# Hybrid encoder layer on eight cores: memory projections in rounded passes, attention values stationary, output weights split earlier

## The chip, the cores and the metric

One Trainium2 chip, 8 cores, one program on all of them, each with its own window of tokens and no exchange between them. The metric is device time of the slowest core, in microseconds, as the median of several executions. TensorE is PE below (PEld its weight loads), VectorE is DVE, ScalarE is ACT, GpSimd is POOL, SyncE (SP) issues the DMAs.

## The reference, cut to what matters

A transformer layer over 1024 tokens of width 1024, fp32. Each core computes 128 output tokens and all that they need of the tokens ahead.

```python
proj = rms_norm(x, g_mix) @ w_in
y_a = gated_deltanet(...)              # 4 heads of 128, a scan over 16 chunks of 64 tokens
y_b = indexed_sparse_attention(...)    # top 256 of 1024 keys per query, 8 heads of 64
x = x + concat([y_a, y_b]) @ w_out
k, v = split(rms_norm(mem, g_mem) @ w_xkv)   # 256 memory tokens, 1024 x 1024 weights
x = x + softmax(q k^T) v @ w_xo              # 4 heads of 128
x = x + (silu(gate) * up) @ w_down           # d_ff 2816
```

In the sparse attention, for each head h: logits (128 queries x 1024 keys) plus a score that masks and places keys, exp, then probabilities times values, divided by the row's sum.

## The kernel before, in words

**The order.** `make_plan` (L124) writes one list of steps, and every engine walks it (`run`, L636) and does its own part of each step, in order. An engine's queue is thus fixed by the list; semaphores alone join the queues.

**Units of weights.** All weights stream through SBUF as 126 full units of 128 x 1024 fp32 (512 KB), issued by SP (`load`, L647) into raw buffers WR: a ring of RING = 3, then from the output weights on one of RAW_C = 10. For most units a "split" follows (`splits` in the plan): ACT copies WR rounded to fp32r into WS (L1344), DVE subtracts it from WR and writes the rounded rest (L1658). DVE's half waits for ACT's, and ACT's waits until PE has used the WS slot's last unit. `mm3` (L822 to L824) then multiplies two such pairs in three passes: low by high, high by low, high by high. WS has 3 slots up to the output projection and 6 behind it.

**The memory units** (`memory`, L1207) are the exception: no split, MT (the normalised, transposed memory, 128 x 8 x 256) and WR go into plain fp32 matmuls (L1217), 8 units x 2 tiles x 2, each in two records. `mem_tr` transposes M0 on PE (L1204), and ACT copies the four banks to MT.

**The stages around it.** First, ahead of 200 us, the threshold of the top 256 keys is found in 32 "rounds", each an ACT pass over the scores (L1455) and three tiny DVE steps, one waiting for the other. Between them stand the transposes of the keys (`k_tr`, PE L935, ACT L1402) and the copies of the values out of PSUM (`v_out`). In the next stage the GDN chunk matrices of batches 0 and 1 are inverted (`prep`: PE "tri" L1047, 32 records; "y" steps copied by ACT, "z" steps by DVE L1887 and a transpose L1889), beside the query units g0 to g3, whose `conv`, `silu` and taps run on ACT and DVE; `q_stats` (PE L1015) needs the last of them.

From 350 us batches 2 and 3 are inverted, and with their steps alternate the scan's steps for chunks 0 to 7 and one half of a memory unit each (`mem_half` for the first tile, `unit_mem` for the second). A chunk of the scan is: ks (PE L1112) -> u (DVE L1897) -> v (PE L1126) -> vn (ACT) -> s (PE L1133) -> S (DVE L1908) -> the next ks. POOL makes the gates of batches 2 and 3 (L783, L791) ahead of that. `mem_v` and `mem_k` take the projections out; `mem_k` is a chain ACT square, DVE sum, ACT root, DVE reciprocal, DVE product.

From 434 us a loop joins chunks 8 to 15 with heads 0 to 7:

```python
    for h, c in enumerate(range(8, NCHUNK)):
        add("ks", c)
        ...
        add("probs", h)
        add("v", c)
        if h + 1 < SH:
            add("logits", h + 1)
        ...
            add("s", c)
        ...
        add("values", h)
```

`logits` is PE L1163 (two banks), a DVE step over 1024 columns (L1921), an ACT exp (L1550); `probs` is eight PE transposes (L1177) with one bank copied to PT by ACT and one by DVE (L1930); `values` is eight matmuls with PT stationary (128 x 128) and 64 columns of vD2 moving (L1185). Behind the loop DVE divides by the sums (yB, L1936), PE transposes yB, ACT and DVE split it into YT, and the output projection begins with `unit_wo` (L1241), whose first three splits stand behind the first `unit_wo` in the plan.

**DMA order on SP** in this stretch: M0, gM, vD2 (2 MB), two broadcast rows; after `m_tr` 4: kD2 (2 MB) and the remaining memory and first output units, each once its raw slot is free; after chunk 12's v: eight more units; after `y_lo` 2 (both halves of YT) all others.

## Time and profile before

| | |
|---|---|
| median of 3 runs | 654.01 us (653.5 to 674.14) |
| the profiled execution | 654.99 us |
| its span on the profiled core (core 1, the slowest) | 653.3 us |
| spans of the 8 cores | 647.3 to 653.3 us |
| mean granted TensorE clock | 0.964 to 0.968 of full speed |
| busy | PE 577.4 us (88%), DVE 393.9 (60%), ACT 341.5 (52%), POOL 63.3 (10%) |
| DMA | 84.47 MB, 129 GB/s over the span |

Times of rows are microseconds from the start of the span. In a timeline row stand start, duration, engine, line, operation, output <- input, shapes, the count of merged instructions, and in brackets how long the engine was idle ahead of it and what released it. "issue" there means that nothing the profile shows was waited for. The profiled execution is 0.15% above the median.

### The profile page before, as it was taken

What the parts mean: (1) busy time and instruction counts of PE and PEld (TensorE: products, weight loads), DVE (VectorE), ACT (ScalarE), POOL (GpSimd) and SP (SyncE); (2) the same over time, 40 slices, a digit from 0 to 9 for tenths busy, and PEclk for the clock granted to TensorE, in tenths of its full rate; (3) what the DMA queues carried; (4) which work ended last, traced back from release to release, by engine and by line L of the source; (5) the groups of instructions that cost most, each with busy time, mean ns of one, the idle gap of its engine ahead of it and who ended that gap; (6) DMA issues with size and microseconds to landing.
All of it is one profiled execution on the core that took longest, in us unless ns stands there. A gap on an engine that the chain in (4) does not pass through costs nothing.

```text
span 653.3 us, 11052 instructions; the slowest of 8 cores (647.3 to 653.3 us)
## 1 busy us (share of the span) xinstructions
PE 577.4 (88%) x4568; PEld 464.3 (71%) x4568; DVE 393.9 (60%) x601; ACT 341.5 (52%) x527; POOL 63.3 (10%) x92
## 2 busy tenths in 40 slices
PE   1899989977989998899898999989978677999986
PEld 1788877677988886677796565667766465788864
DVE  3963717772233559975666423654557747899883
ACT  4743645648774874413645111323355455888772
POOL 2682000000001001100005100111100000000000
PEclk9999979997999999999899999999997777999999
DMA  8634311024125121122119522200531936999990
GB/s 225 227 116 139 124 33 33 0 98 162 33 65 185 41 66 51 48 65 66 65 41 275 202 68 67 65 1 2 162 128 56 306 121 206 269 334 339 315 334 37
DMA packets 21760, 84.47 MB, mean 129 GB/s; under 512 B 2715, under 2 KB 2766, under 8 KB 21198
## 3 DMA queue, kind: packets, MB, share of 16 engines
q1 hardware_dynamic: 21710, 83.76, 40.3%
q8 instruction: 36, 0.59, 0.4%
q14 instruction: 14, 0.11, 0.1%
HBM read 79.03 MB, written 4.72 MB: 128 GB/s over the span
## 4 chain that ended last, share of the span: by engine, by line
PE 59%; DVE 16%; ACT 12%; issue 6%; DMA 6%; POOL 1%; DVEq 0%; SPq 0%; ACTq 0%; POOLq 0%
PE ps L822 11%; PE ps L823 10%; PE ps L824 10%; PE ps L1047 5%; PE ps L1217 4%; DMA WR<-weights 4%; ACT tally L1455 4%; DVE WS L1658 3%; PE ps L1185 2%; ACT WS L1344 2%; PE ps L1163 2%; PE ps L946 2%; DVE xn L1680 2%; PE ps L1133 1%; DMA X<-xw 1%
## 5 line engine op out<-in xcount | busy, mean ns | idle before, releaser
L1658 DVE TENSOR_TENSOR WS<-WR,WS 128x1024 fp32r<-128x1024 f32 x116 | 140.9, 1228 | 95.5 <-ACT WS L1344 91.9
L1344 ACT ACTIVATE WS<-WR 128x1024 fp32r<-128x1024 f32 x116 | 120.8, 1054 | 44.7 <-PE ps L824 29.2
L822 PE MATMUL ps<-WS,HS 128*128 128x256 f32 (+1 forms) x288 | 88.1, 306 | 2.0 <-DVE WS L1658 1.1
L823 PE MATMUL ps<-WS,HS 128*128 128x256 f32 (+1 forms) x288 | 86.1, 299 | 0.0
L824 PE MATMUL ps<-WS,HS 128*128 128x256 f32 (+1 forms) x288 | 85.9, 298 | 0.0
L822 PE MATMUL ps<-HS,WS 128*128 128x512 f32 (+2 forms) x176 | 68.4, 389 | 1.7 <-ACT vD L1344 1.7
L823 PE MATMUL ps<-HS,WS 128*128 128x512 f32 (+2 forms) x176 | 65.6, 373 | 0.0
L824 PE MATMUL ps<-HS,WS 128*128 128x512 f32 (+2 forms) x176 | 65.5, 372 | 0.0
L822 PEld LDWEIGHTS ps<-WS,HS 128*128 128x128 f32 x288 | 56.4, 196 | 5.5 <-DVE WS L1658 2.2
L824 PEld LDWEIGHTS ps<-WS,HS 128*128 128x128 f32 x288 | 56.2, 195 | 1.4
L823 PEld LDWEIGHTS ps<-WS,HS 128*128 128x128 f32 x288 | 56.3, 196 | 1.1
L1455 ACT ACTIVATE tally<-score,cand 128x1024 f32<-128x1024 f32 x32 | 36.8, 1149 | 18.8 <-DVE cand L1760 14.3
L822 PE MATMUL ps<-WS,HO 128*128 128x512 f32 x96 | 40.1, 418 | 3.5 <-DVE HO L1662 3.5
L822 PEld LDWEIGHTS ps<-HS,WS 128*128 128x128 f32 (+1 forms) x176 | 32.9, 187 | 9.5 <-issue 2.6
L824 PE MATMUL ps<-WS,HO 128*128 128x512 f32 x96 | 38.7, 403 | 0.0
L823 PE MATMUL ps<-WS,HO 128*128 128x512 f32 x96 | 38.7, 403 | 0.0
L823 PEld LDWEIGHTS ps<-HS,WS 128*128 128x128 f32 (+1 forms) x176 | 33.0, 188 | 6.4 <-issue 0.5
L824 PEld LDWEIGHTS ps<-HS,WS 128*128 128x128 f32 (+1 forms) x176 | 33.0, 187 | 6.4
L1344 ACT ACTIVATE Ym<-ps 128x512 f32<-128x512 f32 x20 | 11.8, 593 | 48.9 <-PE ps L1047 48.8
L1217 PE MATMUL ps<-WR,MT 128*128 128x512 f32 x64 | 31.6, 616 | 0.0
L1047 PEld LDWEIGHTS ps<-Tm,Am 64*64 64x64 f32 x640 | 20.9, 138 | 11.8 <-issue 11.1
L1047 PE MATMUL ps<-Tm,Am 64*64 64x64 f32 x640 | 23.4, 225 | 5.8 <-DVE Tm L1876 3.3
(325 smaller groups left out, 1036.0 us busy)
## 6 DMA issues: line engine op xcount, KB each, us to landing
WR<-weights SPq DMA_DIRECT2D x126, 512.0 KB, 8.2
X<-xw SPq DMA_DIRECT2D x8, 512.0 KB, 13.1
...
```

Source lines behind the costliest of these rows:

```text
L822: pe.matmul(acc, lhs[1], rhs[0], start=start, stop=False, skip_group_check=True)
L823: pe.matmul(acc, lhs[0], rhs[1], start=False, stop=False, skip_group_check=True)
L824: return pe.matmul(acc, lhs[0], rhs[0], start=False, stop=stop, skip_group_check=True)
L946: mm = pe.matmul(ps[:, 4 + e % 2, :], qI[:, h // 2, h % 2, :], kI[:, part, half * BANK:(half + 1) * BANK], start=(part == 0), stop=(part = ...
L1047: mm = pe.matmul(ps[r, bank, c], lhs[r, c], rhs[r, c], start=True, stop=True)
L1163: mm = pe.matmul(ps[:, half, :], qD[r, a, :], kD2[r, a, half * BANK:(half + 1) * BANK], start=True, stop=True)
L1185: mm = pe.matmul(ps[:, 5, h * SD:(h + 1) * SD], PT[:, t // 4, (t % 4) * P:(t % 4 + 1) * P], vD2[:, t, h * SD:(h + 1) * SD], start=(t == 0) ...
L1217: mm = pe.matmul(ps[:, t, :], MT[:, kk, t * P:(t + 1) * P], WR[raw_slot(n)][:, k * BANK:(k + 1) * BANK], start=(kk == 0), stop=(kk == KT - ...
L1344: return act.activation(dst, src, ACT.Copy, **kw)
L1455: act.activation(tally[:, :], score[:, :], ACT.Sign, bias=cand[:, 0:1].bitcast(F32), scale=-1.0, accum_out=count[:, 0:1]).then_inc(rank_co ...
L1658: dve.tensor_tensor(s[:, 1, 0:cols], WR[raw_slot(n)][:, 0:cols], s[:, 0, 0:cols].bitcast(F32), ALU.subtract).then_inc(pair_split, 1)
L1680: dve.scalar_tensor_tensor(xn[:, i % 2, :], X[:, t, :], rs[:, i:i + 1], gB[:, :], ALU.mult, ALU.mult).then_inc(n_xn, 1)
```

## The change

- The memory units are split like the others and multiplied with `mm3`; MT becomes a pair (rounded part by ACT, rest by a new DVE step in `mem_tr`), and PE's second `mem_tr` and the first memory matmul wait for the DVE part. MT's second part lies where vD2 goes, so vD2 is loaded behind the last memory unit.
- `splits` are also made after each memory unit, so that the first three output units (k = 4, 5, 6) are split beside memory units 5 to 7, and memory units 0 to 2 beside g1 to g3.
- In the loop, values of a head pair are computed together with 64 columns of vD2 stationary and 128 columns of PT moving, the two heads of the pair in the two column halves of the array; PT exists twice. The transposes of head h stand at the end of turn h, behind the logits of head h + 1, and the first half of the logits stands ahead of v in every second turn.
- The sums are brought to the transposed layout by PE (`dsa_sum`, 8 matmuls with a broadcast reciprocal against the identity) and one ACT copy, so that yB comes out transposed and is not transposed behind the loop. `gdn_norm` stands behind `dsa_out`.
- PT's second buffer takes 4 KB: RAW_C falls to 9 and 7 instead of 8 units are loaded ahead of `y_lo` 2.
- Two of the rounds move from ahead of `k_tr` (1, ..) and a split to behind them.

```diff
-RAW_C = 10
+RAW_C = 9
...
-PAIR_SPLITS = [n for n in range(NU) if n not in POOL_SPLITS and UNITS[n][0] != "mem"]
+PAIR_SPLITS = [n for n in range(NU) if n not in POOL_SPLITS]
...
-            if UNITS[n][0] != "mem":
-                plan.append(("split", n))
-                most -= 1
+            plan.append(("split", n))
+            most -= 1
...
-    some(5)
+    some(3)
     for i in range(4):
         add("k_tr", 1, i)
     splits()
+    some(2)
     use("dv", 0, 1, hold=True)
...
     def memory(i):
-        return [[("mem_half", AT["mem", i])], [("use", "mem", i)]]
+        return [[("mem_half", AT["mem", i])], [("use", "mem", i), ("splits",)]]
...
     for h, c in enumerate(range(8, NCHUNK)):
+        last = c == NCHUNK - 1
         add("ks", c)
         if c >= 14:
             add("qs", c)
-        add("probs", h)
+        if last:
+            add("probs", h)
+        elif h % 2:
+            add("logits_0", h + 1)
+        elif h:
+            add("values", h // 2 - 1, 0)
+            add("values", h // 2 - 1, 1)
         add("v", c)
-        if h + 1 < SH:
+        if not last:
+            if h % 2 == 0:
+                add("logits_0", h + 1)
             add("logits", h + 1)
-        if c < NCHUNK - 1:
             add("s", c)
         if c >= 14:
             add("out", c)
-        add("values", h)
+        if not last:
+            add("probs", h)
     add("dsa_sum")
+    add("values", SH // 2 - 1, 0)
+    add("values", SH // 2 - 1, 1)
+    add("dsa_out")
     add("gdn_norm")
-    add("dsa_out")
...
-        MT = at("MT", [P, KT, N_MEM], 196)
+        MT = [at(f"MT{s}", [P, KT, N_MEM], kb, F32R) for s, kb in ((0, 196), (1, 95))]
...
-        PT = at("PT", [P, 2, BANK], 111)
+        PT = [at(f"PT{i}", [P, 2, BANK], kb) for i, kb in enumerate((111, 152))]
...
             sp.wait_ge(m_tr, 4)
-            sp.dma_start(kD2[:, :, :].rearrange("p a t -> p (a t)"), kd_dram[:, :]).then_inc(d_in, 16)
+            sp.wait_ge(d_out, 32)
+            sp.dma_start(kD2[:, :, :].rearrange("p a t -> p (a t)"), kd_dram[:, :]).then_inc(kd_in, 16)
             for n in range(N_MEMORY + RING, N_WO + RING):
                 load(n)
 
+            sp.wait_ge(unit_done, AT["mem", 7] + 1)
+            sp.dma_start(vD2[:, :, :].rearrange("p t c -> p (t c)"), vd_dram[:, :]).then_inc(vd_in, 16)
+
             sp.wait_ge(sc_v, 13)
-            for n in range(N_WO + RING, N_WO + RING + 8):
+            for n in range(N_WO + RING, N_WO + RING + 7):
                 load(n)
...
-            def values(h):
-                pe.wait_ge(pte, 2 * h + 2)
-                if h == 0:
+            def values(a, part):
+
+                pe.wait_ge(pte[part], 2 * a + 2)
+                if (a, part) == (0, 0):
                     pe.wait_ge(p1_read[0], P1_NO[2, "z5"])
...
+                for t in range(TT // 2 * part, TT // 2 * (part + 1)):
+                    for hh in range(2):
+                        h = 2 * a + hh
+                        mm = pe.matmul(ps[SD * hh:SD * (hh + 1), 5, a * P:(a + 1) * P], vD2[:, t, h * SD:(h + 1) * SD],
+                                       PT[hh][:, part, (t % 4) * P:(t % 4 + 1) * P], start=(t == 0), stop=(t == TT - 1),
+                                       skip_group_check=True)
+                if part:
+                    mm.then_inc(pv, 1)
+
+            def dsa_sum():
+
                 pe.wait_ge(yb, 1)
-                for a in range(4):
-                    mm = pe.transpose(ps[:, 2, a * P:(a + 1) * P], yB[:, a * P:(a + 1) * P], ident[:, :])
+                pe.wait_ge(pte[0], SH)
+                for h in range(SH):
+                    mm = pe.matmul(ps[SD * (h % 2):SD * (h % 2 + 1), 2, h // 2 * P:(h // 2 + 1) * P],
+                                   bc(lrec[:, h:h + 1], [P, SD]), ident[:, :], start=True, stop=True)
                 mm.then_inc(yb_tr, 1)
...
                 for k in range(2):
                     kk = 2 * (i % 4) + k
-                    mm = pe.matmul(ps[:, t, :], MT[:, kk, t * P:(t + 1) * P], WR[raw_slot(n)][:, k * BANK:(k + 1) * BANK],
-                                   start=(kk == 0), stop=(kk == KT - 1), skip_group_check=True)
+                    mm = mm3(ps[:, t, :], [MT[s][:, kk, t * P:(t + 1) * P] for s in range(2)], ws(n, k * BANK, (k + 1) * BANK),
+                             kk == 0, kk == KT - 1)
...
             def dsa_sum():
                 dve.wait_ge(ex, SH)
-                clink(dve.reciprocal(lrec[:, :], lsum[:, :]))
-                dve.wait_ge(pv, SH)
-                dve.tensor_tensor(heads(yB[:, :], SD), heads(ps[:, 5, :], SD), bc(lrec[:, :].unsqueeze(2), [P, SH, SD]),
-                                  ALU.mult).then_inc(yb, 1)
+                dve.reciprocal(lrec[:, :], lsum[:, :]).then_inc(yb, 1)
 
             def dsa_out():
+                dve.wait_ge(y_rec, 1)
+                dve.wait_ge(pv, SH // 2)
+                dve.tensor_tensor(yB[:, :], yB[:, :], ps[:, 5, :], ALU.mult).then_inc(yb, 1)
                 dve.wait_ge(y_hi, 1)
-                low(YT[:, 1, 4:8, :], v4(ps[:, 2, :]), YT[:, 0, 4:8, :]).then_inc(y_lo, 1)
+                dve.wait_ge(yb, 2)
+                low(YT[:, 1, 4:8, :], v4(yB[:, :]), YT[:, 0, 4:8, :]).then_inc(y_lo, 1)
...
+            def mem_tr(t):
+                for j in range(2):
+                    dve.wait_ge(m_hi, 2 * t + j + 1)
+                    hi, lo = (MT[s][:, 4 * j:4 * j + 4, t * P:(t + 1) * P] for s in range(2))
+                    low(lo, v4(ps[:, j, :]), hi).then_inc(m_lo, 1)
```

Left out: declarations of semaphores, `logits` cut into `logits_0` and `logits`, `pte` as one semaphore per bank, ACT's parts.

## Rows read from the trace of the kernel before

**Rows 1.** Windows: busy us by engine (count), then PEclk, DMA share, GB/s.
```profile
360.00:388.00 28.00, 27.91 (x348) 16.67 (x344) 10.94 (x18) 3.57 (x7) 2.39 (x3) 1.00 0.40 137
...
434.00:486.00 52.00, 51.41 (x436) 39.98 (x432) 24.08 (x48) 19.12 (x36) 7.07 (x7) 1.00 0.28 92
...
620.00:635.00 15.00, 12.75 (x57) 9.85 (x56) 12.45 (x13) 11.29 (x14) 0.00 (x0) 1.00 1.00 338
```

**Rows 2.** Timeline, 148 to 193 us: start, duration, what, [idle before <- releaser].
```profile
148.64 1.15 ACT L1455 ACTIVATE tally<-score,cand 128x1024 f32<-128x1024 f32 x1 [0.61 <-DVE cand L1760]
...
149.79 1.25 ACT L1402 ACTIVATE kD<-ps,cols_t 128x512 f32<-128x512 f32 x2
...
150.60 1.94 PE L935 MATMUL ps<-ident,kn 128*128 128x128 f32 x8 [5.78 <-ACT kD L1402]
...
165.42 0.60 ACT L1344 ACTIVATE vD<-ps 128x512 f32<-128x512 f32 x1 [2.18 <-PE ps L824]
...
192.38 0.47 PE L822 MATMUL ps<-HS,WS 128*128 128x512 f32 x1 [1.67 <-ACT vD L1344]
```

**Rows 3.** Timeline, 343 to 349 us, ahead of the scan.
```profile
343.27 0.63 ACT L1504 ACTIVATE qsq<-qT 128x512 f32<-128x512 f32 x1
...
343.95 1.05 PE L1015 MATMUL ps<-ones,qsq 128*128 128x1 f32 x8 [1.56 <-ACT qsq L1504]
...
348.12 1.04 POOL L783 TENSOR_TENSOR gU<-gdec,Us 128x512 f32<-128x512 f32 x1 [81.91 <-PE ps L1047]
```

**Rows 4.** The page's costliest groups: the two halves of a weight split.
```profile
L1344 ACT ACTIVATE WS<-WR 128x1024 fp32r<-128x1024 f32 x116 | 120.8, 1054 | 44.7 <-PE ps L824 29.2
...
L1658 DVE TENSOR_TENSOR WS<-WR,WS 128x1024 fp32r<-128x1024 f32 x116 | 140.9, 1228 | 95.5 <-ACT WS L1344 91.9
```

**Rows 5.** Timeline, 355 to 415 us, the stage with the memory projections.
```profile
355.46 0.69 DVE L1870 SCALAR_TENSOR_TENSOR Am<-ps,gam 128x512 f32<-128x512 f32 x1 [1.24 <-POOL gam L791]
...
357.90 0.71 DVE L1876 STREAM_TRANSPOSE Tm<-TTm 128x512 f32<-128x512 f32 x1
...
360.03 1.98 PE L1217 MATMUL ps<-WR,MT 128*128 128x512 f32 x4
...
366.18 1.10 PE L1047 MATMUL ps<-Ym,TTm 64*64 64x64 f32 x32
...
414.43 0.66 PE L1112 MATMUL ps<-S,kT 128*64 128x128 f32 x8
```

**Rows 6.** Timeline, 268 to 271 us: a quarter unit of twelve rounded passes.
```profile
267.95 0.50 PE L822 MATMUL ps<-HS,WS 128*128 128x512 f32 x1
...
270.57 0.39 PE L824 MATMUL ps<-HS,WS 128*128 128x512 f32 x1
...
270.89 1.15 PE L988 MATMUL ps<-kT 128*64 128x64 f32 x32
```

**Rows 7.** Timeline, 415 to 419 us, behind the last memory unit.
```profile
415.13 0.61 DVE L1897 SCALAR_TENSOR_TENSOR u<-ps,ned,vT 128x128 f32<-128x128 f32 x2 [1.40 <-PE ps L1112]
...
418.44 0.36 ACT L1344 ACTIVATE vn<-ps 128x256 f32<-128x256 f32 x1
```

**Rows 8.** Timeline, 450 to 454 us, one turn of the loop over heads.
```profile
450.93 1.22 DVE L1921 CUSTOM_DVE_ANT_0 L<-score,ps 128x1024 f32<-128x1024 f32 x1 [1.51 <-PE ps L1163]
...
451.26 2.00 PE L1185 MATMUL ps<-vD,PT 128*128 128x64 f32 x16
...
452.19 1.15 ACT L1550 ACTIVATE L<-L,lmax 128x1024 f32<-128x1024 f32 x1 [2.78 <-DVE lmax L1921]
...
453.19 0.66 PE L1112 MATMUL ps<-S,kT 128*64 128x128 f32 x8
```

**Rows 9.** Head of the output projection: one window, then the timeline.
```profile
490.50:495.80 5.30, 5.15 (x12) 3.80 (x12) 3.34 (x4) 1.70 (x2) 0.00 (x0) 0.50 0.01 3
...
486.10 0.69 DVE L1936 TENSOR_TENSOR yB<-ps,lrec 128x512 f32<-128x512 f32 x1 [1.46 <-PE ps L1185]
...
490.65 0.77 PE L822 MATMUL ps<-WS,YT 128*128 128x512 f32 x1 [3.15 <-DVE WS L1658]
```

More of the change, by code:

```diff
@@ L289, in memory @@
     def memory(i):
-        return [[("mem_half", AT["mem", i])], [("use", "mem", i)]]
+        return [[("mem_half", AT["mem", i])], [("use", "mem", i), ("splits",)]]
     add("mem_norm")
     between = [[], [], [("mem_tr", 0)], [("mem_tr", 1)]] + [x for i in range(4) for x in memory(i)] + [[("mem_v",)]]
-    between += [x for i in range(4, 8) for x in memory(i)] + [[("mem_k",)], [], [("mem_k_tr",)], [("logits", 0)]]
+    between += [x for i in range(4, 8) for x in memory(i)] + [[("mem_k",)], [], [("mem_k_tr",)], [("logits_0", 0), ("logits", 0)]]
     for i, part in enumerate(GDN_PARTS):
@@ L422, in build_layer @@
         WR = [at(f"WR{i}", [P, 1024], 20 + 4 * i) for i in range(RING)]
-        WR += [at(f"WR{RING + i}", [P, 1024], (152 if i < 8 else 56 - 32) + 4 * i) for i in range(RAW_C)]
+        WR += [at(f"WR{RING + i}", [P, 1024], (156 if i < 7 else 56 - 28) + 4 * i) for i in range(RAW_C)]
         WS = [at(f"WS{i}", [P, 2, 1024], (32 if i < RING else 88 - 24) + 8 * i, F32R) for i in range(WS_C)]
@@ L716, in _ @@
             sp.wait_ge(y_lo, 2)
-            for n in range(N_WO + RING + 8, NU):
+            for n in range(N_WO + RING + 7, NU):
                 load(n)
@@ L1151, in chunk_out, with logits_0 @@
                 mm.then_inc(p0_out[0], 1)
-            def logits(h):
-                a, r = h // 2, slice(SD * (h % 2), SD * (h % 2 + 1))
+            def logits_0(h):
                 if h:
@@ L1160, in logits, with logits_half @@
                     pe.wait_ge(dq_tev, 1)
-                    pe.wait_ge(d_in, 32)
-                for half in range(2):
-                    mm = pe.matmul(ps[:, half, :], qD[r, a, :], kD2[r, a, half * BANK:(half + 1) * BANK], start=True, stop=True)
-                mm.then_inc(lg, 1)
+                    pe.wait_ge(kd_in, 16)
+                logits_half(h, 0)
+            def logits(h):
+                logits_half(h, 1).then_inc(lg, 1)
+            def logits_half(h, half):
+                a, r = h // 2, slice(SD * (h % 2), SD * (h % 2 + 1))
+                return pe.matmul(ps[:, half, :], qD[r, a, :], kD2[r, a, half * BANK:(half + 1) * BANK], start=True, stop=True)
             def probs(h):
@@ L1173, in probs @@
                     if h:
-                        pe.wait_ge(pte, 2 * h - 1 + half)
+                        pe.wait_ge(pte[half], h)
                     for q in range(4):
@@ L1336, in _ @@
                  "dq_tr": dq_transposes, "z_tr": z_transposes, "prep": prep, "ks": from_keys, "v": new_v, "s": to_state, "qs": from_state,
-                 "out": chunk_out, "logits": logits, "probs": probs, "values": values, "dsa_out": dsa_out, "mem_tr": mem_tr,
+                 "out": chunk_out, "logits_0": logits_0, "logits": logits, "probs": probs, "values": values, "dsa_sum": dsa_sum, "mem_tr": mem_tr,
                  "mem_half": mem_half, "unit_mem": unit_mem, "mem_k_tr": mem_k_tr, "unit_wo": unit_wo, "gdn_out": gdn_out, "norm": norm, "unit_xq": unit_xq,
@@ L1554, in probs, with dsa_sum @@
                 act.wait_ge(ptr, 2 * h + 1)
-                if h:
-                    act.wait_ge(pv, h)
-                copy(PT[:, 0, :], ps[:, 2, :]).then_inc(pte, 1)
+                if h >= 2:
+                    act.wait_ge(pv, h // 2)
+                copy(PT[h % 2][:, 0, :], ps[:, 2, :]).then_inc(pte[0], 1)
+            def dsa_sum():
+                act.wait_ge(yb_tr, 1)
+                copy(yB[:, :], ps[:, 2, :]).then_inc(y_rec, 1)
             def dsa_out():
-                act.wait_ge(yb_tr, 1)
-                copy(YT[:, 0, 4:8, :], v4(ps[:, 2, :])).then_inc(y_hi, 1)
+                act.wait_ge(yb, 2)
+                copy(YT[:, 0, 4:8, :], v4(yB[:, :])).then_inc(y_hi, 1)
             def mem_norm():
@@ L1571, in mem_tr @@
                     act.wait_ge(m_tr, 2 * t + j + 1)
-                    copy(MT[:, 4 * j:4 * j + 4, t * P:(t + 1) * P], v4(ps[:, j, :])).then_inc(m_ev, 1)
+                    copy(MT[0][:, 4 * j:4 * j + 4, t * P:(t + 1) * P], v4(ps[:, j, :])).then_inc(m_hi, 1)
             def mem_k():
@@ L1642, in _ @@
                  "conv": conv, "silu": silu_of, "z_out": z_out, "q_stats": q_stats, "dq_out": dq_out, "dq_tr": dq_tr_, "z_tr": z_tr_,
-                 "prep": prep, "v": new_v, "qs": from_state, "logits": logits, "probs": probs, "dsa_out": dsa_out,
+                 "prep": prep, "v": new_v, "qs": from_state, "logits": logits, "probs": probs, "dsa_sum": dsa_sum, "dsa_out": dsa_out,
                  "mem_norm": mem_norm, "mem_tr": mem_tr, "mem_k": mem_k, "mem_v": mem_v, "gdn_norm": gdn_norm, "gdn_out": gdn_out, "mem_k_tr": mem_k_tr,
@@ L2047, in _ @@
                  "q_stats": q_stats, "dq_out": dq_out, "prep": prep, "ks": from_keys, "s": s_step, "out": chunk_out, "logits": logits,
-                 "probs": probs, "dsa_sum": dsa_sum, "dsa_out": dsa_out, "mem_norm": mem_norm, "mem_k": mem_k, "gdn_norm": gdn_norm, "gdn_out": gdn_out, "add": add,
+                 "probs": probs, "dsa_sum": dsa_sum, "dsa_out": dsa_out, "mem_norm": mem_norm, "mem_tr": mem_tr, "mem_k": mem_k, "gdn_norm": gdn_norm, "gdn_out": gdn_out, "add": add,
                  "norm": norm, "xattn": xattn, "ff_act": ff_act, "ff_tr": ff_tr})
```

33 lines of the change are left out of this document (12 added, 21 removed).

## The prediction

> **What bounds the kernel now.** I read the page's slices first (which engine is full where), then windows over the changed stages, then their timelines. The windows are to show that no engine is full all the way, but PE is full where the change takes work from it: 27.9 of 28 us beside the memory units, 51.4 of 52 in the loop over heads [rows 1]. At 620 to 635 us PE is busy 12.75 of 15 us with the DMA engines full at 338 GB/s: the end of the feed-forward is set by the weights' arrival [rows 1]. The timelines are to show what stands next behind PE: early on PE idles 5.8 us for an ACT copy [rows 2]; ahead of the scan a chain of ACT and DVE steps ends in an idle PE [rows 3]; at the output projection PE waits 3.15 us for a split and then runs at half clock [rows 9]. So each PE saving has to be followed to the queue that is nearly as late.
>
> All terms are against the profiled execution (654.99 us, 1.0 above the median of 654.01). Minus is a gain.
>
> **1. Two rounds moved behind the key transposes.** A round costs about 1.8 us (1.15 and 0.61 of waiting [rows 2]). ACT's key copy comes 3.6 us earlier than 149.79, so PE idles 2.1 instead of 5.78 us. PE's next two units then end over 3.6 us earlier, but the ACT queue has the same content: only where it waited for PE, 2.18 us at 165.42, does it gain, and PE waits for ACT again at 192.38. So 3.6 shrinks to 2.2, and PE now idles there some 1.67 + 3.6 + 1.5 - 2.2 = 4.6 us (1.5: the slow passes that no longer follow 150.60). After a similar pause the clock was halved: around 490 us PE did 5.15 us of passes at clock 0.50, which costs half of that, 2.5 [rows 9]. I take 2.0 of it: **-0.2** (-2.2 if the clock stays up, +0.3 if not at all helped).
>
> **2. Memory splits 0 to 2 beside g1 to g3.** A split is 1.05 on ACT, then 1.23 on DVE, one after the other [rows 4], and the taps are queued behind it on DVE. The last one stands before the g3 taps, which the square and PE's q_stats wait for; PE is idle already 1.56 us there [rows 3]. The ones of g1 and g2 find room; the last adds some 2.1 to q_stats, then to the triangular steps that release POOL's gates at 348.12, and these lead to Am at 355.46 with only the slowed POOL steps to recover a little: **+1.7** (0 to +2.3).
>
> **3. The low half of MT.** Four DVE steps of 128 x 512, not in the trace; nearest are 0.69 steps [rows 5, 9]. They stand in a DVE stretch that is the chain. With A = 355.46, batch 2's four steps end at A+3.15 (358.61 [rows 5]). New: two lows to 4.55, state and masks (about 1.1), batch 3's four steps 3.15 to 8.8, two lows to A+10.2. Only then may PE start the first memory half, and y1 of batch 3, ks and v are queued behind it on PE: 1.5 (memory, below) + 0.6 + 1.1 + 1.5 + 0.6 brings z1 of batch 2 to A+15.5, where it was at 366.18 = A+10.7 [rows 5]: **+4.8** (0 if DVE finds gaps, +6). PE is idle nearly 4 us ahead of it, so the halved clock may strike here too: **+1.0** between 0 and 2.
>
> **4. Rounded passes.** Four records of a memory half took 1.98 with their tail, 1.9 to the next instruction [rows 5]. Twelve rounded passes of 512 columns took 2.94 to the next instruction (267.95 to 270.89) at a pace of 0.238 [rows 6], so six take 5 x 0.238 + 0.32 = 1.5. 0.4 saved per half. Two are in term 3; the other 14 lie in 366.18 to 414.43 [rows 5], where PE is full. The splits and z copies need about 5 us of DVE in each 6 us round there, and none stands just ahead of a step that PE waits for. **-5.6** (-4 to -7).
>
> **5. Output splits beside the memory.** The sixth memory split and the first two output ones hide as in 4. The third stands behind the last memory unit, ahead of u(5) on DVE and of the mem_k square on ACT. u(5) at 415.13 and vn(5) at 418.44 were what PE waited for [rows 7]; ACT's vn(5) is queued behind mem_k's root, that behind DVE's sum, that behind the split: one split's ACT part and most of the DVE part, **+1.9** (0 to +2.5).
>
> **6. The loop over heads.** Before: about 6.5 a turn, 52 over eight, PE full [rows 1]. The new values are 16 products per pair, 64 columns stationary, 128 moving, alternating halves. Nearest row: ks, the same shape, 8 records (4 products) in 0.66 [rows 8]; four times that is 2.6, without its start some 1.9; I take 2.2, against 2 x 1.93 (451.26 to 453.19 [rows 8]) before. That frees PE by 1.6 a pair, 6.6 over four. But now the chain rules. From the start of L on DVE to the next ks: 1.22 + 0.69 [rows 8, 9], 1.9, as S is queued behind L. Logits take 2.0 (512 columns as [rows 5]).
> Odd turn: ks 0.6, half of the logits 1.0, v 0.6, the other half 1.0, L at 3.2, end at 5.1. Even turn: values need PT of the head before, whose ACT copy (0.60 [rows 2]) is queued behind the exp (1.15 and a read of 0.2) that starts 1.26 after L [rows 8]: 3.2 + 1.26 + 1.35 + 0.6 = 6.4, that is 1.3 into the even turn. Then 2.2 + 0.6 + 2.0 + 1.9: 8.0. First turn (no values) 5.9, last 8.0 (its transposes, out, the reciprocal 4.7, then dsa_sum 1.1 and the last values 2.2). 5.9 + 3 x 5.1 + 3 x 8.0 + 8.0 = 53.2 against 52.3 to the start of yB less a little: **+0.9** (-6 to +7; both ends are rivals below).
> The Trainium skill (TensorEngine Tiling, Performance Considerations, "PSUM Bottleneck") warns that tiling quickens TensorE but not the copies out of PSUM, which can become the bound. The rows above say the same by their own sum: by the first half of that page's rule alone (a swap with column tiling is up to twice as fast) the loop would lose 7.7 us, by the second nearly nothing.
>
> **7. Head of the output projection.** Before: yB 486.10, transposes, YT, low, three splits; PE starts at 490.65 and does 12 passes at half clock in 5.15 [rows 9], 9.8 after the values. New: product 0.69, ACT 0.6, DVE low 0.69, so PE starts 2.3 after the values, WS ready; its pause is then half as long, so I expect full clock, 2.8. 9.8 - 5.1 = 4.7, and y_lo 2 follows the second unit as before (a split of k = 0 is ahead of it on DVE in both). gdn_norm, now behind dsa_out, needs 4.7 and is just in time. **-4.7** (-2.2 at half clock).
>
> **8. One raw buffer less.** From 545 us on loads follow freed buffers; a unit of 0.52 MB takes 1.55 at 338 GB/s [rows 1]. One unit less lies ready, and as arrival sets the end: **+1.5** (0 to +1.6). vD2 lands far ahead of its use.
>
> Sum: -0.2 + 1.7 + 4.8 + 1.0 - 5.6 + 1.9 + 0.9 - 4.7 + 1.5 = +1.3, so 656.3 against 654.99, and on the median 655.3; I give **655**.
>
> **The rivals.**
> - *PE's savings come through.* In 6 the loop follows PE (11.2 a pair instead of 13.1, with some of it lost): about -6; for it speaks PE's full window, against it that S waits behind L. The time: 655 - 6 = 649; if term 3 hides as well, 644. Chance 0.2.
> - *Slower: the two column halves don't run beside each other.* Then a product of 128 columns costs a quarter of a 512-column one, 0.24, 16 of them 3.8, and the even turns are at 9.6: + 4 x 1.6 = 6.5, 661.5. It decides from about 2.6 a pair on. Against it: ks alternates halves and needs 0.66 for 4. Chance 0.1. With it, terms 2, 3 and 5 at their upper ends would come to 665.
> - *The clock stays low at the output projection* (a chain-bound loop leaves PE idle more often): +2.5, and once more in 3: 658.5. Chance 0.15.
> - *The moved work is not on any chain* (terms 2, 3, 5 near 0, the rest as summed): 655 - 8.5 = 646.5. Chance 0.1.
> Forecast: 0.45.
>
> **How the numbers follow.** 655, range 646 to 662: it holds the forecast's own 651 to 659, the clock, most of the slower and most of the faster cases. Over 2% (13 us, about what a measurement of this kernel tells from no change) needs 641 or 667: faster 0.04, same 0.93, slower 0.03.
>
> **What would show it.** Right: L1217's records gone, 96 more of L822 to L824 at 0.23; z1 of batch 2 later than 370; turns alternating near 5 and 8 us with PE idle ahead of values and of ks; the first output pass 2.3 us after the last value at clock 1.00; a pause of 4 to 5 us ahead of the g4 unit. Wrong: even turns under 7 us (the copy of PT is no bound), or equal turns above 6.5 (halves don't overlap); the first memory half under 5 us after Am; no clock drop after pauses of 4 us.

## The result and the profile after

| | before | after |
|---|---|---|
| median | 654.21 us (5 runs, from 653.5) | 665.05 us (5 runs, from 663.33) |
| ratio | | 1.014, 95% interval 1.011 to 1.018 |
| profiled execution | 654.99 us | 665.39 us |
| spans of the 8 cores | 647.3 to 653.3 us | 652.4 to 663.7 us |
| granted clock by core | 0.964 to 0.968 | 0.942 to 0.953 |

The kernel is 1.4% slower: under the 2% line, but outside the range of 646 to 662. Executions in which a whole die ran at a lower clock are left out; the chip of runs a5 to a8 did so nearly always, so of these four I use stage lengths only from stretches that it did not touch.

The change takes work from PE, yet PE is busy 3.3 us longer than before, as its clock fell more often. The page's totals and its clock strip (tenths, 16.6 us a slice):

```profile
PE 580.7 (87%) x4612; PEld 473.4 (71%) x4612; DVE 403.6 (61%) x613; ACT 349.5 (53%) x536; POOL 64.0 (10%) x92
...
PEclk9999979999989999899878799977999687999989
```

The windows of after (core 5) say where; the first and the last answer to [rows 1]:

```profile
360.00:388.00 28.00, 24.51 (x338) 19.37 (x333) 14.06 (x22) 7.16 (x11) 2.08 (x2) 0.88 0.55 171
434.00:440.00 6.00, 3.33 (x58) 2.38 (x52) 2.81 (x7) 0.38 (x1) 2.09 (x2) 1.00 0.00 0
440.00:456.00 16.00, 15.77 (x62) 10.50 (x63) 5.04 (x10) 3.28 (x6) 1.19 (x2) 0.51 0.01 1
...
620.00:635.00 15.00, 10.78 (x48) 8.19 (x47) 11.22 (x12) 9.78 (x13) 0.00 (x0) 0.99 1.00 331
```

and before (core 1), in which the loop over heads begins 5 us earlier, so that its window from 428 us is the one to hold against after's from 434:

```profile
428.00:434.00 6.00, 3.91 (x68) 3.07 (x70) 3.26 (x6) 0.38 (x1) 1.27 (x2) 1.00 0.01 3
434.00:440.00 6.00, 6.00 (x51) 4.63 (x48) 3.13 (x6) 1.75 (x3) 0.94 (x2) 1.00 0.00 0
440.00:456.00 16.00, 16.00 (x133) 12.19 (x133) 7.57 (x15) 5.90 (x12) 3.00 (x3) 1.00 0.01 2
```

From 440 to 456 us PE looks 99% busy, but at clock 0.51 it gets through 62 records where it did 133 (in part of other steps). Just ahead of it PE was busy only 3.33 of 6 us; before had such a thin stretch too, 3.91 of 6, and kept clock 1.00. PE in the timeline of that place, core 5 of after (the loop over heads begins with ks at 438.77):

```profile
434.65 0.66 PE L1122 MATMUL ps<-S,kT 128*64 128x128 f32 x8
436.14 0.65 PE L1136 MATMUL ps<-u,TTm 64*64 64x128 f32 x8 [0.83 <-DVE u L1924]
437.26 0.72 PE L1143 MATMUL ps<-vn,kdec 64*128 64x128 f32 x8 [0.47 <-ACT vn L1367]
438.77 0.66 PE L1122 MATMUL ps<-S,kT 128*64 128x128 f32 x8 [0.79 <-DVE S L1935]
440.23 1.12 PE L1136 MATMUL ps<-u,TTm 64*64 64x128 f32 x8 [0.80 <-DVE u L1924]
...
447.74 1.12 PE L1122 MATMUL ps<-S,kT 128*64 128x128 f32 x8
...
456.59 0.95 PE L1122 MATMUL ps<-S,kT 128*64 128x128 f32 x8
```

The same place in before (core 1):

```profile
431.12 0.65 PE L1126 MATMUL ps<-u,TTm 64*64 64x128 f32 x8 [0.83 <-DVE u L1897]
432.24 0.71 PE L1133 MATMUL ps<-vn,kdec 64*128 64x128 f32 x8 [0.47 <-ACT vn L1344]
433.75 0.66 PE L1112 MATMUL ps<-S,kT 128*64 128x128 f32 x8 [0.79 <-DVE S L1908]
434.34 1.10 PE L1177 MATMUL ps<-ident,L 128*128 128x128 f32 x8
```

Before the change the first three waits stood there too (0.83, 0.47, 0.79), but behind ks(8) came the transposes of head 0, so there was no fourth. Now there is a fourth, and in core 5 v takes 1.12 us right behind it instead of 0.65: half clock. Turns 0 and 1 last 8.97 and 8.85 us. Cores 3, 4 and 7 are like it. In cores 0, 1, 2 and 6 ks(8) itself is already slow, behind three waits only, and full speed is back sooner. Core 1 of after:

```profile
433.85 1.09 PE L1122 MATMUL ps<-S,kT 128*64 128x128 f32 x8 [0.79 <-DVE S L1935]
435.74 1.12 PE L1136 MATMUL ps<-u,TTm 64*64 64x128 f32 x8 [0.80 <-DVE u L1924]
...
443.25 1.09 PE L1122 MATMUL ps<-S,kT 128*64 128x128 f32 x8
...
445.31 0.65 PE L1136 MATMUL ps<-u,TTm 64*64 64x128 f32 x8
```

Its turns 0 and 1 last 9.4 and 5.7 us.

**Stages.** Where each stage ends is a row's start that can be found in every core's timeline. Medians of the eight cores (us), for the kernels that matter; the labels are those of the experiments:

| stage | before | after | a2 | a3 | a4 | a1 | a9 |
|---|---|---|---|---|---|---|---|
| A first tally to the square qsq | 202.8 | 203.3 | 202.9 | 204.6 | 201.4 | 203.2 | 202.7 |
| B to POOL's gates gU | 4.9 | 6.3 | 4.9 | 6.4 | 6.3 | 6.3 | 4.9 |
| C to Am | 7.3 | 7.4 | 7.3 | 8.1 | 7.4 | 7.4 | 7.3 |
| D to z1 of batch 2 | 10.7 | 16.7 | 10.7 | 16.4 | 10.8 | 16.4 | 10.7 |
| E to ks(5) | 48.3 | 43.7 | 48.2 | 43.7 | 48.2 | 43.7 | 48.2 |
| F to ks(8) | 19.3 | 20.9 | 19.3 | 20.9 | 19.3 | 20.9 | 19.3 |
| G turns 0 and 1 | 13.0 | 16.4 | 17.8 | 13.0 | 13.6 | 12.9 | 12.1 |
| H turns 2 to 6 | 33.4 | 33.1 | 32.9 | 33.4 | 33.4 | 33.2 | 33.2 |
| I to the first output pass | 10.5 | 9.8 | 13.4 | 9.3 | 10.5 | 9.8 | 9.8 |
| J to the first residual sum | 18.6 | 17.5 | 18.7 | 17.7 | 17.7 | 16.2 | 16.4 |
| K to the end of the last residual sum | 139.7 | 140.0 | 140.1 | 137.4 | 137.6 | 139.3 | 139.8 |
| A to K | 508.5 | 516.5 | 516.3 | 511.0 | 506.7 | 509.7 | 505.0 |

The median core lost 8.0 us from A to K (the medians of the single stages add up to 6.6 only, as each has another median core). The metric, which takes the slowest core, lost 10.8. G of after is 15.1 us in its best core and 17.8 in its worst, but that spread is the smaller part of this: the two slowest cores, 5 and 0, are those with K at 144.2 and 143.5 us, and G is 17.8 in the one and 15.1 in the other.

### The profile page after: what moved, and what is told of

Read it like the earlier page. It is cut to its first block, busy times and chain, and to the rows that moved or that the text cites. A ratio compares the mean times of both kernels' runs of the same rounds, so it can differ in the third digit from the quotient of the medians.

```text
span 663.7 us, 11169 instructions; the slowest of 8 cores (652.4 to 663.7 us)
## 1 busy us (share of the span) xinstructions
PE 580.7 (87%) x4612; PEld 473.4 (71%) x4612; DVE 403.6 (61%) x613; ACT 349.5 (53%) x536; POOL 64.0 (10%) x92
## 4 chain that ended last, share of the span: by engine, by line
PE 54%; DVE 18%; ACT 13%; issue 7%; DMA 6%; POOL 1%; SPq 0%; DVEq 0%; ACTq 0%
PE ps L832 12%; PE ps L833 10%; PE ps L834 10%; PE ps L1057 5%; DMA WR<-weights 5%; ACT tally L1478 4%; DVE WS L1685 3%; PE ps L1178 3%; ACT WS L1367 3%; PE ps L956 2%; DVE xn L1707 2%; PE ps L1136 1%; PE ps L1143 1%; PE ps L1203 1%; DMA X<-xw 1%
## 5 line engine op out<-in xcount | busy, mean ns | idle before, releaser
L1685 DVE TENSOR_TENSOR WS<-WR,WS 128x1024 fp32r<-128x1024 f32 x124 | 151.1, 1228 | 115.5 <-ACT WS L1367 112.2
L1367 ACT ACTIVATE WS<-WR 128x1024 fp32r<-128x1024 f32 x124 | 129.5, 1054 | 70.1 <-PE ps L834 52.9
L832 PE MATMUL ps<-HS,WS 128*128 128x512 f32 (+2 forms) x176 | 69.6, 395 | 4.4 <-ACT vD L1367 4.4
L833 PE MATMUL ps<-HS,WS 128*128 128x512 f32 (+2 forms) x176 | 66.9, 380 | 0.0
L834 PE MATMUL ps<-HS,WS 128*128 128x512 f32 (+2 forms) x176 | 66.8, 380 | 0.0
L832 PEld LDWEIGHTS ps<-WS,HS 128*128 128x128 f32 x288 | 55.9, 194 | 5.4 <-DVE WS L1685 2.2
L832 PE MATMUL ps<-WS,HO 128*128 128x512 f32 x96 | 41.0, 427 | 3.5 <-DVE HO L1689 3.5
L832 PEld LDWEIGHTS ps<-HS,WS 128*128 128x128 f32 (+1 forms) x176 | 33.7, 192 | 12.5 <-issue 5.3
L833 PE MATMUL ps<-WS,HO 128*128 128x512 f32 x96 | 39.5, 411 | 0.0
L834 PE MATMUL ps<-WS,HO 128*128 128x512 f32 x96 | 39.2, 409 | 0.0
L834 PEld LDWEIGHTS ps<-HS,WS 128*128 128x128 f32 (+1 forms) x176 | 33.7, 192 | 6.6
L833 PEld LDWEIGHTS ps<-HS,WS 128*128 128x128 f32 (+1 forms) x176 | 33.7, 191 | 6.6 <-issue 0.5
L1367 ACT ACTIVATE Ym<-ps 128x512 f32<-128x512 f32 x20 | 11.6, 591 | 33.2 <-PE ps L1057 33.2
L793 POOL TENSOR_TENSOR gU<-gdec,Us 128x512 f32<-128x512 f32 x4 | 5.1, 1288 | 231.6 <-DMA vd_spill<-vD 145.4
```

The lines of the kernel that those rows point to most:

```text
L832: pe.matmul(acc, lhs[1], rhs[0], start=start, stop=False, skip_group_check=True)
L833: pe.matmul(acc, lhs[0], rhs[1], start=False, stop=False, skip_group_check=True)
L834: return pe.matmul(acc, lhs[0], rhs[0], start=False, stop=stop, skip_group_check=True)
L1367: return act.activation(dst, src, ACT.Copy, **kw)
L1685: dve.tensor_tensor(s[:, 1, 0:cols], WR[raw_slot(n)][:, 0:cols], s[:, 0, 0:cols].bitcast(F32), ALU.subtract).then_inc(pair_split, 1)
```

## The experiments

Each kernel differs from before, after or another experiment by the edit shown. Ratios are to the kernel before on the same chip.

**a1_first_turn.** After, with the transposes of head 0 back behind ks(8):

```diff
             add("values", h // 2 - 1, 1)
+        else:
+            add("probs", 0)
...
-        if not last:
+        if h and not last:
             add("probs", h)
```

> The changed kernel, but the transposes of head 0 stand right behind ks of chunk 8, where they stood before the change; all else is as changed. Theory 'clock': the extra time comes where the new order leaves PE idle, so that the granted clock falls to 0.50; the worst place is the start of the loop, where nothing stands between ks(8) and v(8) any more. With the transposes there again, PE is busy and the clock should stay at 1.00 from 434 to 460 us in all cores: the first two turns take about 5.9 and 5.7 us instead of 9.0 and 8.8 (or 9.4 and 5.7), the spread of the cores shrinks, and the whole comes to 657 to 660 us against 665. Theory 'chain': the loss is the length of the added dependent steps; then the first turn keeps over 8 us and the time is within 2 us of 665.

657.1 us, ratio 1.005 (1.003 to 1.008). G fell from 16.4 to 12.9, and the spans of the cores close to 647.3 to 654.9. A short stretch at half clock stays: in seven of the eight cores turn 0 takes 7.7 us, where the eighth has 6.1. Windows of core 0:

```profile
434.00:440.00 6.00, 5.25 (x32) 3.94 (x33) 1.99 (x4) 0.98 (x2) 1.04 (x1) 0.72 0.01 3
440.00:456.00 16.00, 13.12 (x119) 9.01 (x118) 7.98 (x16) 5.13 (x10) 2.84 (x3) 1.00 0.00 0
```

The clock is back at 1.00 by 440 us. Moving one step of 1.1 us gave back nearly two thirds of the loss.

**a5_filler and a15_filler_again** (one kernel): the transposes stay where the change put them; eight transposes of the identity, used by nobody, stand in the gap.

```diff
+        else:
+            add("fill")
...
+            def fill():
...
+                        pe.transpose(ps[:, 2 + half, q * P:(q + 1) * P], ident[:, :], ident[:, :])
```

> The changed kernel with eight PE transposes of the identity added between ks and v of chunk 8, into banks that PE overwrites afterwards; their output is not used, everything else is as changed. This is work without a purpose, about 1.1 us. Theory 'clock': it keeps PE busy where it had idled, the granted clock falls for a shorter time at the loop's start, turn 0 and turn 1 together take 13 to 15 us instead of 15 to 18, and the time is lower than the changed kernel's: 657 to 661 against some 663 to 665. Theory 'order' (what helped when the transposes of head 0 stood there was that they were done earlier, not that PE was busy): the filler costs up to 1.1 us, 664 to 666.

> The same kernel as a5_filler, for its whole time, which a5's disturbed chip did not give well. Theory 'clock': as a1_first_turn, ratio to the kernel before 1.004 to 1.008 against the changed kernel's 1.014. Theory 'order': 1.014 to 1.016.

658.1 us in the second run, ratio 1.003 (0.999 to 1.007). The first ran on the chip named above, and its ratio of 0.993 (0.987 to 1.000) is not used. G is 12.9 us in both, as in a1. Windows of core 2 in a5:

```profile
434.00:440.00 6.00, 5.21 (x38) 3.83 (x37) 1.30 (x3) 0.38 (x1) 1.04 (x1) 0.72 0.00 0
440.00:456.00 16.00, 14.14 (x128) 9.90 (x127) 8.27 (x16) 5.14 (x9) 2.37 (x3) 1.00 0.01 2
```

More work, less time: the order of the useful steps was not the cause, PE's idleness behind ks(8) was. "Order" has fallen.

**a2_loop_only, a3_memory_only, a4_rounds_only**: the change taken apart, each part alone on the kernel before. a2 has the plan of the loop, the two PT, values by pairs, `dsa_sum` and 9 raw buffers; a3 has the splits of the memory units and those beside them, the pair MT, `mm3` in `memory` and the late vD2; a4 is:

```diff
-    some(5)
+    some(3)
     for i in range(4):
         add("k_tr", 1, i)
     splits()
+    some(2)
```

> The kernel before with the loop part alone: values of a pair, two PT, logits in halves, sums by PE, 9 raw buffers; memory units plain as before, no rounds moved. Theory 'clock': the drop at the loop's start belongs to the loop part, so from ks(8) to the first output pass it takes 58 to 60 us as in the changed kernel (57.0 before), and the output head and later passes give back some 1 us; 654 to 659. Theory 'memory is the whole loss': the loop part alone is faster than before, 649 to 651.

> The kernel before with the memory part alone: units split and rounded, MT as a pair, the first three output splits beside them, vD2 loaded late; the old loop, 10 raw buffers, no rounds moved. Theory 'clock': POOL's gates come 1.7 to 2.5 us later, and from Am to ks(8) it takes 81 to 82 us instead of 78.3, of which over 3 us lie in two stretches at clock 0.50 or so; the old loop keeps clock 1.00 at its start: 657 to 660. Theory 'instruction counts': the rounded passes save 5.6 us and it is 650 or less.

> The kernel before with two of the rounds moved behind the key transposes and nothing else. Prediction's term: -0.2, so 653 to 654.5 against 654; if the pause ahead of g4 costs more at clock 0.50 than was given back, up to 656; if PE's gain comes through, 652.

Ratios 1.012 (1.008 to 1.015), 1.006 (1.004 to 1.008) and 1.002 (0.999 to 1.005). a2 is above what I expected: G is 17.8 us in nearly all cores, and without the early output splits the new head is worse, as I (13.4) shows:

```profile
493.00 0.63 ACT L1369 ACTIVATE YT<-yB 128x512 fp32r<-128x512 f32 x1 [1.94 <-DVE yB L1966]
...
498.02 0.76 PE L834 MATMUL ps<-WS,YT 128*128 128x512 f32 x1 [5.85 <-DVE WS L1687]
```

YT is there at 494.3, but PE waits 5.85 us for the splits. a3 bears out the terms: A +1.8 by the splits, D +5.7, E -4.6, F +1.6. In B stands a loss of 1.5 that I had not priced; a4 has it too, so that its gain of 1.4 in A is gone in B. The three ratios together would make 1.020; 3.6 us of that (0.6%) is a2's own loss in I (13.4 against 9.8), and the rest is the change's 1.014.

a4 also shows what the gap alone does not explain. Its loop is the old one, with the transposes in their place, and still ks(8) runs at half clock in four of eight cores, behind the same three waits; those four have a turn 0 of 7.8 to 8.1 us instead of 6.5. Core 0 of a4:

```profile
431.00 1.12 PE L1113 MATMUL ps<-S,kT 128*64 128x128 f32 x8 [0.79 <-DVE S L1909]
...
433.96 0.70 PE L1127 MATMUL ps<-u,TTm 64*64 64x128 f32 x8
```

So a short fall at ks(8) comes with the three waits that were always there, in some cores and not in others. With the fourth wait it comes in every core and lasts some 10 or 17 us, where in core 0 of a4 v is nearly at full speed again 3 us after ks(8).

**a7_output_splits and a8_recombined.** a7 is before with output splits beside plain memory units; a8 adds the loop part as in a1, with 9 raw buffers.

```diff
-        return [[("mem_half", AT["mem", i])], [("use", "mem", i)]]
+        return [[("mem_half", AT["mem", i])], [("use", "mem", i), ("splits",)]]
```

> The kernel before with the first three output units split beside memory units 5 to 7, which stay plain; nothing else. In the run of the memory part alone, yB to the first output pass took 3.3 us instead of 4.6 and from there to the first addition 17.7 instead of 18.6. If these belong to the early splits, it is 651 here, minus what the splits delay ahead of ks(8) (78.3 us from Am; up to 80.2 by the prediction's term of +1.9).

> The loop part with the transposes of head 0 behind ks(8) and the early output splits, but memory units plain, no rounds moved, 9 raw buffers. Theory 'clock and memory chain': from Am to ks(8) 78.3 us, ks(8) to yB 53 to 54, to the first output pass 2.1, to the first addition 16 to 17: 3 to 4 us less than before in all, 649 to 651, which beats both kernels. Rival (the loop part loses by itself, whatever the clock): 653 or more.

Am to ks(8) took 88 us in both instead of 78.3: 10 us lost to three steps, far beyond what either theory gave. ACT in a7 (core 0):

```profile
404.85 1.06 ACT L1344 ACTIVATE WS<-WR 128x1024 fp32r<-128x1024 f32 x1 [4.89 <-DMA WR<-weights]
...
416.27 1.06 ACT L1344 ACTIVATE WS<-WR 128x1024 fp32r<-128x1024 f32 x1 [6.91 <-DMA WR<-weights]
...
422.52 1.06 ACT L1344 ACTIVATE WS<-WR 128x1024 fp32r<-128x1024 f32 x1 [5.19 <-DMA WR<-weights]
```

A plain unit keeps its raw buffer until PE has used it, so the output unit that follows in the same buffer is loaded only then, and the split that stands at once in ACT's queue blocks it. In the change the memory units are split, and a raw buffer is free when its split is done: the early output splits need the split memory units. The whole times, 1.011 (0.999 to 1.022) and 1.014 (1.004 to 1.024), are too uncertain to tell anything more. That the early splits cost those 10 us is shown by a9 below, which is a8 with the splits elsewhere and has 78.3 us there again. In a8 five of eight cores did G in 11.4 us: with neither the gap nor a fall, the turns are 6.1 and 5.3.

**a6_nine_buffers**: before with RAW_C = 9 and 7 units ahead.

> The kernel before with 9 raw buffers instead of 10 and 7 units loaded ahead of the output projection instead of 8; nothing else. Prediction's term: +1.5, with arrival setting the end: 654.5 against 653. If the buffer is worth nothing: within 0.5 of 653.

It has no ratio. K is 140.5 us in the median against 138.2 in a7 with 10 buffers on that chip, which points to 2 us.

**a9_plain_memory**: a version without the losses that I could name. It is a8 (plain memory units, no rounds moved, transposes of head 0 behind ks(8)) with the three early output splits in turns 2, 4 and 6 of the loop and with 10 raw buffers:

```diff
-RAW_C = 9
+RAW_C = 10
...
-        return [[("mem_half", AT["mem", i])], [("use", "mem", i), ("splits",)]]
+        return [[("mem_half", AT["mem", i])], [("use", "mem", i)]]
...
             add("values", h // 2 - 1, 1)
+            splits(1)
...
-        PT = [at(f"PT{i}", [P, 2, BANK], kb) for i, kb in enumerate((111, 152))]
+        PT = [at(f"PT{i}", [P, 2, BANK], kb) for i, kb in enumerate((111, 180))]
```

> The loop part with the transposes of head 0 behind ks(8); memory units plain, no rounds moved; the three early output splits stand behind the values of turns 2, 4 and 6; PT's second buffer lies in the raw slot that is filled last, so that there are 10 raw buffers again (7 units are loaded ahead). Theory: all losses of the changed kernel are named (clock at the loop's start, the memory chain, the missing raw buffer), so this version has none of them: POOL's gates and Am as in the kernel before, from Am to ks(8) 78.3 us, ks(8) to yB 52.2, to the first output pass 2.1, to the first addition 16 to 17.5, from there to the end as with 10 buffers. 4 to 5 us less than before, ratio 0.992 to 0.994. If a loss remains that I have not named, the ratio is 0.997 or above.

650.68 us against 653.8: ratio 0.995 (0.993 to 0.997), faster than before and after, if 1 us short of the expectation. Stages B to F are those of before; the new gains are in G, I and J. Four cores still have a longer turn: two a turn 0 of 7.7 us, at half clock from ks(8) on, and two a turn 1 of 7.0. PE in core 3, one without:

```profile
433.91 0.66 PE L1127 MATMUL ps<-S,kT 128*64 128x128 f32 x8 [0.79 <-DVE S L1940]
434.50 1.10 PE L1196 MATMUL ps<-ident,L 128*128 128x128 f32 x8
...
440.01 0.66 PE L1127 MATMUL ps<-S,kT 128*64 128x128 f32 x8 [1.48 <-DVE S L1940]
```

and in core 1, one with a long turn 1, where the clock falls behind the wait of 1.48 us ahead of ks(9) (turn 0 has no values to stand there any more):

```profile
436.10 0.66 PE L1127 MATMUL ps<-S,kT 128*64 128x128 f32 x8 [1.48 <-DVE S L1940]
...
438.40 1.22 PE L1183 MATMUL ps<-kD,qD 64*128 64x512 f32 x1
```

**a10_logits_ahead**: a9 with the logits of head 1 around ks(8).

```diff
     add("s", 7)
+    add("logits_0", 1)
...
-            add("probs", 0)
+            add("logits", 1)
         add("v", c)
+        if h == 0:
+            add("probs", 0)
         if not last:
-            if h % 2 == 0:
+            if h % 2 == 0 and h:
                 add("logits_0", h + 1)
-            add("logits", h + 1)
+            if h:
+                add("logits", h + 1)
```

> As a9_plain_memory, and the logits of head 1 stand ahead of and behind ks(8), where PE waits 0.8 us for S and 0.8 us for u. From ks(8) to yB 51 to 51.5 us instead of 52.2, clock 1.00 all through; the rest the same, so 0.5 to 1 us less than a9. If the loop's start follows the chain of S and not PE, it is the same as a9.

Ratio 0.997 (0.995 to 0.999), no gain over a9. ks(8) to yB is 52.2 us in seven of eight cores, as in the undisturbed cores of a9 and not the 51 to 51.5 of my expectation. The wait has moved (core 0):

```profile
436.65 1.15 ACT L1582 ACTIVATE L<-L,lmax 128x1024 f32<-128x1024 f32 x1 [4.57 <-DVE lmax L1957]
...
437.80 0.36 ACT L1376 ACTIVATE vn<-ps 128x256 f32<-128x256 f32 x1
...
438.21 0.72 PE L1152 MATMUL ps<-vn,kdec 64*128 64x128 f32 x8 [1.26 <-ACT vn L1376]
```

The exp, now earlier, stands ahead of vn(8) in ACT's queue. The rival of my expectation was right: the turn follows the chain.

**a11_memory_later, a12_splits_later**: a3 with the memory units two steps later, and a3 with its first three splits behind q_stats.

```diff
-    between = [[], [], [("mem_tr", 0)], [("mem_tr", 1)]] + [x for i in range(4) for x in memory(i)] + [[("mem_v",)]]
+    between = [[], [], [("mem_tr", 0)], [("mem_tr", 1)], [], []] + [x for i in range(4) for x in memory(i)] + [[("mem_v",)]]
```

```diff
     def splits(most=NU):
+        if early and next_split == AT["mem", 0]:
+            return
...
+    early = False
     add("mem_norm")
+    splits(1)
...
         add("prep", 2, part)
+        if i == 0:
+            splits(2)
```

> The memory part alone (as a3), with the eight memory units two steps of the plan later, so that y1, ks, v and z1 of batch 2 are not queued on PE behind the wait for the last low half of MT. Prediction's term 3 (+4.8 and a clock fall of +1.0, here behind Am) rests on this wait. If so, from Am to ks(8) it takes 76 to 79 us instead of 80.8 to 82.2, and the whole is 2 to 4 us under a3. If the wait only moves (the end of the memory chain with mem_k then holds ks(8) up), 80 or more.

> The memory part alone (as a3), with the first three memory splits behind q_stats instead of beside g1 to g3. Prediction's term 2 says that these splits delay q_stats and with it POOL's gates and Am; in a3 the gates came some 3 us later than in the runs without the memory part. If so, the gates come 2.5 to 3.5 us earlier than in a3, and Am to ks(8) gets longer by what of the splits stands in DVE's chain ahead of the memory (0 to 3).

a11: D went back to 10.4 us, so PE's wait for the last low half is what made it 16.4; but F rose to 25.6, as the end of the memory chain now holds up ks(8). Am to ks(8) is 80 us instead of 81, and the whole 1.010 (1.007 to 1.014), worse than a3. a12: B is 4.9 again, but C is 11.6 instead of 7.3: the splits stand in front of Am on DVE. Ratio 1.008 (1.005 to 1.011). The cost of the memory part can be moved, not shed: its DVE steps stand in a stretch in which DVE is the chain.

**a13_filled_start, a14_plain_nine, a16_after_mended.**

a13 is a9 with

```diff
     add("ks", 7)
+    add("fill", 5)
     add("v", 7)
+    add("fill", 3)
     add("s", 7)
+    add("fill", 5)
```

a14 is a9 with `RAW_C = 9` and PT's second buffer at 152; a16 is after with `probs(0)` as in a1, `RAW_C = 10` and PT's second buffer at 180.

> As a9_plain_memory, with 13 transposes of the identity on PE in the waits of chunk 7 (5 behind ks, 3 behind v, 5 behind s; output not used). In a9's profile four of eight cores had turns of 7.0 to 7.7 us at the loop's start where the others had 6.1 and 5.3. Theory 'clock': with PE busier ahead of ks(8) no core has them, ks(8) to yB is 52.2 in all, and as the slowest core counts the median falls by 0 to 1.5 us. If the fall there has another cause, the same cores-by-cores mix stays and it is 0 to 0.5 us slower for the filler.

> As a9_plain_memory with 9 raw buffers, as the changed kernel has. From the runs with 9 and with 10 buffers on one chip (139.6 and 140.1 against 137.5 and 137.9 us from the first addition to the end) the tenth buffer is worth 2 us: ratio to the kernel before 0.998 where a9's is 0.995. If those differences were something else: 0.995 as a9.

> The changed kernel with the two mends outside the memory part: transposes of head 0 behind ks(8), and 10 raw buffers with PT's second buffer in the slot that is filled last. What stays of the loss is the memory part with its splits. If the parts add, it is a9's ratio plus 0.006 (the memory part alone): 1.000 to 1.003, that is, no gain is left from the whole change with the memory part in it.

a13: 0.993 (0.990 to 0.996), not to be told from a9. Turn 0 is 6.1 us in all eight cores, so the falls at ks(8) are gone; but four cores have a turn 1 of 7.1 to 8.0 us, where a9 had two. My theory held for one half of the rest at most: the waits of chunk 7 are not what makes turn 1 long. The wait of 1.48 us ahead of ks(9) was left as it was, and no run fills it. a14: 0.997 (0.994 to 1.000), 1.7 us above a13 in the medians of one chip; K is 140.4 against 138.7. It points to a buffer worth 1.5 to 2 us, but the intervals overlap, and K was 139.8 in a9 with 10 buffers and 139.7 and 140.0 in before (10) and after (9). a16: 1.002 (0.999 to 1.005), as forecast: the parts add, and with the memory part in it nothing of the gain is left.

## Why the prediction was wrong

The sum was +1.3; the median core lost 8.0, the slowest 10.8. The step that failed is term 6, the first two turns of the loop: they were priced at full clock and ran at half. From ks(8) to yB the forecast had 53.2 us, and the median core took 57.1 (55.9 to 58.3; before 52.3). That is 3.9 of the 6.7 us between forecast and median core. Term by term:

**1, rounds: -0.2.** The sum came out near, partly by luck: in a4 A gained 1.4, more than forecast, and B lost 1.4, which the forecast did not have. The pause ahead of g4 came (4.40 us; forecast 4.6), and g4's first passes ran at half clock, at a pace of 0.43 us instead of 0.23:

```profile
187.40 0.60 PE L832 MATMUL ps<-HS,WS 128*128 128x512 f32 x1 [4.40 <-ACT vD L1367]
187.79 0.63 PE L833 MATMUL ps<-HS,WS 128*128 128x512 f32 x1
```

**2, memory splits 0 to 2: +1.7.** Right as far as the chain goes (a3: A +1.8). Not seen: around q_stats the clock fell as well, and stage B grew by 1.4 us in after, 1.5 in a3, and as much in a4, which has none of these splits.

**3, low half of MT: +4.8 and +1.0.** D grew by 6.0. The path is the forecast's: last low half, PE's wait, half clock, z1 of batch 2 17.2 us behind Am in this core (forecast 15.5, and more with the clock).

```profile
344.18 3.65 PE L1071 MATMUL ps<-ident,kT 128*128 128x128 f32 x16
...
356.91 0.69 DVE L1897 SCALAR_TENSOR_TENSOR Am<-ps,gam 128x512 f32<-128x512 f32 x1 [2.70 <-PE ps L998]
...
364.94 1.27 DVE L1689 TENSOR_TENSOR MT<-ps,MT 128x512 fp32r<-128x512 f32 x2
...
366.36 0.77 PE L832 MATMUL ps<-WS,MT 128*128 128x512 f32 x1 [3.49 <-DVE MT L1689]
...
374.13 1.04 PE L1057 MATMUL ps<-Ym,TTm 64*64 64x64 f32 x30
```

The first row is the fall of term 2: 16 transposes took 3.65 us, and eight at full clock take 1.1.

**4, rounded passes: -5.6.** E gave -4.6. **5, output splits and mem_k: +1.9.** F gave +1.6. Both have the right sign, and both measured less than forecast.

**6, the loop: +0.9.** The step that failed. The forecast let turn 0 last 5.9 us and turn 1 5.1, at full clock. They took 16.4 together in the median core and 17.8 in the worst, where 11.4 is what a8 and a9 show at full clock. The steady turns came out as said, 5.3 and 7.5 (forecast 5.1 and 8.0), with PE behind S and behind PT:

```profile
461.82 1.22 DVE L1948 CUSTOM_DVE_ANT_0 L<-score,ps 128x1024 f32<-128x1024 f32 x1 [3.62 <-PE ps L1178]
462.97 0.68 DVE L1935 TENSOR_TENSOR S<-Sl,ps 128x512 f32<-128x512 f32 x1
...
463.71 0.66 PE L1122 MATMUL ps<-S,kT 128*64 128x128 f32 x8 [0.45 <-DVE S L1935]
...
468.98 0.66 PE L1122 MATMUL ps<-S,kT 128*64 128x128 f32 x8 [0.45 <-DVE S L1935]
...
470.13 1.97 PE L1203 MATMUL ps<-PT,vD 128*64 128x128 f32 x32 [0.50 <-ACT PT L1367]
```

A pair's 16 products take 1.97 us, and one head took 2.00 before [rows 8]; I had taken 2.2. PE's saving of 2 us a pair is real, and the pair of turns went from 13.0 to 12.8: the DVE and ACT chain took the rest, so the rival "PE's savings come through" is out, and at 1.97 instead of 3.8 us so is "the two column halves don't run beside each other". By the Trainium skill (TensorEngine Tiling (Array Packing), Performance Considerations, "PSUM Bottleneck") the copies out of PSUM may become the bound once tiling has made TensorE quicker. The trace agrees: PE now waits 0.50 us for PT's copy out of PSUM ahead of the values, and 0.45 us ahead of each ks for S, which stands behind DVE's reading of the logits.

**7, head of the output projection: -4.7.** In core 5, from the last value to the end of the 12 passes it took 5.2 us, at clock 1.00, instead of 9.8:

```profile
497.03 0.69 DVE L1964 TENSOR_TENSOR yB<-yB,ps 128x512 f32<-128x512 f32 x1 [3.01 <-PE ps L1203]
...
499.16 0.50 PE L832 MATMUL ps<-WS,YT 128*128 128x512 f32 x1 [2.25 <-DVE YT L1689]
```

Right in cores 3, 4, 5 and 7. In cores 0, 1, 2 and 6 the first passes ran at half clock after the same wait, and it took 6.8 us (core 1):

```profile
491.94 0.80 PE L832 MATMUL ps<-WS,YT 128*128 128x512 f32 x1 [2.25 <-DVE YT L1689]
```

J is 17.7 to 18.6 us in these four and 16.2 to 17.2 in the others.

**8, one raw buffer less: +1.5.** Not settled: K grew by 0.3 only from before to after, and a6 and a14 point to 1.5 to 2. What made K 144.2 us in core 5 and 143.5 in core 0 stays open.

The clock was in the rivals, but at the output projection and in term 3. At the first it struck in four of eight cores, in term 3 as priced. What I had missed is in the diff: the forecast followed what each moved step delays, and not what it had covered. With `probs` taken from behind ks(8), nothing stood between ks and v of the first turn. By the Trainium skill (TensorE: Matmul & The Clock Gate, "A second HAM failure mode: psum-queue depth-cycling") short pauses between groups of matmuls, when frequent, are enough to make the clock swing and cost throughput. The trace agrees in that the longest pause from 434 to 440 us is 0.83 us (core 5); but the clock did not swing here, it stayed low for over 10 us.

Open: why the clock falls at ks(8) in some cores and at v(8) in others, and comes back so much sooner in the first; and whether the wait ahead of ks(9) is what still makes some cores lose 1.8 to 2.7 us in turn 1 of a9 and a13.
